# Spreads of tiles 5 and 6 on TensorE placed ahead of expert sums 3 and 4, and both tiles' dots ahead of the table's readings on VectorE

### Which function is being tuned?

```python
def peer_ffn(x, w_query, sub_keys, expert_u, expert_v):
    def chunk(xc):
        q = (xc @ w_query).reshape(PEER_CHUNK, PEER_HEADS, 2, PEER_KEY_DIM // 2)
        s = jnp.einsum('chpk,pnk->chpn', q, sub_keys).astype(jnp.float32)
        s1, i1 = lax.top_k(s[:, :, 0], PEER_TOPK)
        s2, i2 = lax.top_k(s[:, :, 1], PEER_TOPK)
        ...
        g = jax.nn.softmax(sc, axis=-1)
        u = expert_u[e]
        v = expert_v[e]
        a = jax.nn.gelu(jnp.einsum('cd,chkd->chk', xc, u).astype(jnp.float32))
        return jnp.einsum('chk,chkd->cd', (g * a).astype(xc.dtype), v)
```

### What does the change do?

On TensorE the spread of tile 5 moves ahead of the expert sum of tile 3, and the spread of tile 6 moves from behind the table's first two readings to a place ahead of the expert sum of tile 4 and of the last four entries of the table. On VectorE the dots of tile 6 move from behind `give(0)` to a place ahead of `look_givers(0)`. No instruction is added or removed, and GpSimd's and ScalarE's programs stay as they are.

```diff
             dots(4, 0)
             dots(5, 0)
+            dots(6, 0)
             look_givers(0); look_givers(1)
             give(0)
             for i in range(6, TILES):
-                dots(i, 0)
+                if i > 6:
+                    dots(i, 0)
                 if i in GIVERS:
                     dots(i, 1)
...
             spread(4, 0)
             enter_takers(TAKERS[0] + 4, TAKERS[0] + 8)
+            spread(5, 0)
             expert_sum(3)
             enter_takers(TAKERS[0] + 8, TAKERS[0] + 12)
-            spread(5, 0)
+            spread(6, 0)
             expert_sum(4)
             enter_takers(TAKERS[0] + 12, TILES)
             look_givers(0); look_givers(1)
             for i in range(6, TILES):
-                spread(i, 0)
+                if i > 6:
+                    spread(i, 0)
                 expert_sum(i - 1)
```

### What did one profiled run look like?

The page is one execution under the profiler, slowest core; times in us unless marked ns, Lnnn a source line. Parts: engine busy times, 40 slices in busy tenths (PEclk is TensorE's granted clock), DMA queues, the critical chain, the costliest instruction groups (busy, mean ns, idle before and its releaser), DMA issues.

```text
span 614.8 us, 6872 instructions; the slowest of 8 cores (609.0 to 614.8 us)
## 1 busy us (share of the span) xinstructions
PE 463.9 (75%) x2650; PEld 227.0 (37%) x2650; DVE 264.3 (43%) x484; ACT 156.0 (25%) x332; POOL 93.3 (15%) x139
## 2 busy tenths in 40 slices
PE   1939997799898889866558446657798788967766
PEld 0616553366465556532102002223274443321211
DVE  3604222262235746554000003253959897653435
ACT  4403112331226435431000003001463441110101
POOL 2400132000101002110000003020111222221120
PEclk9979999699999899887757666765679986575556
DMA  8999999999999999999999999999999999899994
GB/s 226 337 341 341 341 322 342 346 340 338 335 335 340 339 342 341 337 332 337 345 343 344 340 339 341 335 346 333 341 335 337 339 330 323 282 317 350 338 340 155
DMA packets 21605, 202.36 MB, mean 329 GB/s; under 512 B 2881, under 2 KB 3299, under 8 KB 4193
## 3 DMA queue, kind: packets, MB, share of 16 engines
q0 software_dynamic: 11376, 119.23, 56.8%
q1 hardware_dynamic: 10196, 82.68, 40.3%
HBM read 204.05 MB, written 0.26 MB: 332 GB/s over the span
## 4 chain that ended last, share of the span: by engine, by line
DMA 55%; PE 29%; DVE 6%; issue 4%; SPq 2%; ACT 2%; DVEq 0%; POOL 0%; POOLq 0%; ACTq 0%
DMA w_pair<-in_weights 46%; DMA uv_slot<-in_experts,expert_s 6%; PE kv L1378 6%; PE kv L1700 5%; PE mid L1718 4%; DVE junk L1231 4%; DMA uv_slot<-in_experts,last_rows 3%; PE kv L1387 3%; PE kv L1362 2%; PE side L1362 2%; PE mid L1397 1%; PE kv L1648 1%; PE side L1754 1%; PE turn L1362 1%; DVE w_lo L889 1%
## 5 line engine op out<-in xcount | busy, mean ns | idle before, releaser
L889 DVE TENSOR_TENSOR w_lo<-w_pair,w_hi 128x1024 fp32r<-128x1024 f32 x64 | 77.0, 1237 | 124.4 <-ACT w_hi L592 124.4
L1231 DVE CUSTOM_DVE_ANT_0 junk<-uv_slot,kv 128x1024 f32<-128x1024 f32 x84 | 98.9, 1218 | 70.9 <-DMA uv_slot<-in_experts,expert_s 35.8
L592 ACT ACTIVATE w_hi<-w_pair 128x1024 fp32r<-128x1024 f32 x64 | 65.6, 1052 | 126.7 <-DMA w_pair<-in_weights 123.4
L1378 PE MATMUL kv<-w_hi,tok_hi 128*128 128x512 f32 (+1 forms) x192 | 66.3, 428 | 5.2 <-ACT w_hi L592 5.1
L1378 PE MATMUL kv<-w_hi,tok_lo 128*128 128x512 f32 (+1 forms) x192 | 62.4, 407 | 0.0
L1387 PE MATMUL kv<-w_lo,tok_hi 128*128 128x512 f32 (+1 forms) x192 | 57.0, 406 | 4.1 <-DVE w_lo L889 3.8
L456 POOL DMA_DIRECT2D w_pair<-in_weights x36 | 19.5, 542 | 189.5 <-PE side L1362 70.1
L1700 PE MATMUL kv<-xp,sel_high 96*128 96x512 f32 x64 | 31.8, 612 | 17.1 <-DVE dot L1231 17.1
L1378 PEld LDWEIGHTS kv<-w_hi,tok_hi 128*128 128x128 f32 (+1 forms) x192 | 34.0, 189 | 28.6 <-issue 16.4
L817 ACT ACTIVATE act_t<-dot 128x1 f32<-128x1 f32 x42 | 12.3, 294 | 115.2 <-DVE dot L1231 115.2
L1387 PEld LDWEIGHTS kv<-w_lo,tok_hi 128*128 128x128 f32 (+1 forms) x192 | 34.8, 184 | 16.6 <-DVE w_lo L889 6.7
(11 more groups left out here) (281 smaller groups left out, 462.7 us busy)
## 6 DMA issues: line engine op xcount, KB each, us to landing
w_pair<-in_weights SPq DMA_DIRECT2D x44, 1024.0 KB, 20.5
w_pair<-in_weights POOLq DMA_DIRECT2D x36, 1024.0 KB, 18.9
w_pair<-in_weights SPq DMA_DIRECT2D x16, 2048.0 KB, 20.7
w_pair<-in_weights POOLq DMA_DIRECT2D x8, 2048.0 KB, 20.5
hid<-in_hid SPq DMA_DIRECT2D x4, 544.0 KB, 11.5
uv_slot<-in_experts,expert POOLq DMA_INDIRECT x16, 17.1
out_h<-out_sb SPq DMA_DIRECT2D x1, 256.0 KB, 2.0
rpb<-in_rpb SPq DMA_DIRECT2D x1, 224.0 KB
```

Source lines behind the costliest of these rows:

```text
L592: act.activation(w_hi[i % SPLITS][:], w_slot[n % RING][:, first:first + 1024], ACT.Copy).then_inc(ev["hi_ready"], 1)
L889: dve.tensor_tensor(w_lo[i % SPLITS][:], w_slot[n % RING][:, first:first + 1024], w_hi[i % SPLITS][:].bitcast(F32), ALU.subtract).then_inc ...
L1231: dve.tensor_tensor_reduce(junk[:, half], uv_of(i)[:, half], kv[:, half], 1.0, 0.0, ALU.mult, ALU.add, dot[:, n, b:b + 1]).then_inc(ev["do ...
L1378: ins = pe.matmul(kv[0:size, base + 512 * h:base + 512 * (h + 1)], tok[:, k, first:first + size], hi[:, 512 * h:512 * (h + 1)], start=k == ...
```

### How long did it take before?

| | before |
|---|---|
| time, median of 3 runs | 616.92 us |
| time of the profiled execution | 616.65 us |
| span of its slowest core (core 6) | 614.8 us |
| spans of the 8 cores | 609.0 to 614.8 us |
| granted TensorE clock, core 6 | 0.800 of full speed |
| TensorE matmul busy | 463.9 us (75%) |
| VectorE busy | 264.3 us (43%) |
| ScalarE busy | 156.0 us (25%) |
| GpSimd busy | 93.3 us (15%) |
| DMA, mean over the span | 329 GB/s |
| share of DMA in the chain that ended last | 55% |
| share of TensorE in it | 29% |

### Faster or slower?

New time over old: 1.0043, so close to no change.

| | before | changed |
|---|---|---|
| time, median of 22 runs each | 616.68 us (614.05 to 624.91) | 618.97 us (616.99 to 624.20) |
| ratio to before, 95% interval | | 1.0043 (1.0027 to 1.0059) |
| time of the profiled execution | 616.65 us | 619.03 us |
| span of its slowest core | 614.8 us (core 6) | 617.2 us (core 1) |
| spans of the 8 cores | 609.0 to 614.8 us | 609.1 to 617.2 us |

The kernel became 0.43% slower, a small loss but clear of noise. The page of its slowest core, core 1, shows next to nothing of it: the same 6872 instructions, TensorE busy for 464.6 us against 463.9, VectorE for 264.4 against 264.3.

What follows compares the result with a forecast made beforehand. DMA engines were taken to set the expert stage's end, with the change shifting the TensorE and VectorE chain: 1.2 us later table less about 0.6 us slack leaves 0.6 us; 616.9 + 0.5 = 617.4 us, range 614.2 to 620.5 us.

Steps and rivals of the forecast that it cites:

- the 0.5 us: Whole kernel: the later chain's 0.6 us, some of it lost in the noise, added to 616.9 us to give 617.4 us.
- The early dots of tile 6: VectorE before the table's first reading: two halves of 1.22 us fill 2.03 us idle; only about 0.6 us can be returned.
- From the given codes to the second dots: Codes at 465.70 us, then turn 0.64, ScalarE copy about 0.5, half spread 0.70; second dots possible at about 467.7 us.
- The spread of tile 6 delays the table: TensorE, busy 450 to 460 us: table about 1.2 us later, second dots of tile 6 0.6, sums 3 and 4 about 1.1.
- The later chain carries the 0.6 us on to the end: TensorE and VectorE chain, table to about 537 us: second dots' 0.6 us delay carries on, some lost in the noise.
- The DMA engines lose time only where a buffer comes free late: Expert stage: DMA sets the end, moving 281 GB/s from 520 to 530 us against about 340 in the stretches around it.
- Strongest way to the other side: TensorE reaches the table no later; 2.4 us of dots leave VectorE's chain, giving 614.5 us; faster by over 2%: chance 0.01.

### Why was the prediction right in direction and too small in size?

The prediction was 617.4 us, 0.5 us above the time before, within 614.2 to 620.5 us. Measured were 618.97 us against 616.68 us, or a ratio of 1.0043 (1.0027 to 1.0059), about 2.3 to 2.7 us. The direction was right and the time lay in the range, but the 0.5 us stood for another cause than the one that cost the time. That the sign came out right is thus luck.

**Main cause of the outcome.** The spread of tile 6 was moved out of the stretch in which TensorE reads the table and waits for the given codes, which VectorE works out from the readings. With it gone, TensorE's wait for the codes grew from 0.63 to 1.56 us, and on some cores the granted clock fell to the lower of its two levels (1.2 GHz) at 466 to 470 us: on none of eight cores before, on three and on six in the two traces of the changed kernel. On a core that stayed low for 6.8 us the next two readings took 3.62 us and not 1.89 us, the dots of tile 7 came 29.0 us after those of tile 3, against 26.5 us on the cores without a fall and 25.8 us before, and the core ended 4.1 us later than those without a fall, counted the same way (170.7 against 166.5 us; before 166.8 us). Four cores that stayed low for 3.4 us ended only 0.7 us later (167.2 us). Since the slowest core sets the time, two or three cores with the longer fall are enough. With eight spare matmuls (1.2 us) put into that wait and everything else as late as in the changed kernel, no core fell and the ratio to before was 1.0000 (0.9977 to 1.0023); the changed kernel took 618.68 us and this one 616.46 us on the same chip. The reverse was shown in the traces, though not in the time: with about 0.6 us of the same spread merely left out and nothing moved, all eight cores fell, and the ratio was 1.0020 (0.9989 to 1.0050). The Trainium skill, "TensorE: Matmul & The Clock Gate", section "What's actually happening", says that a gate sets the clock by how busy TensorE has been recently and that the clock has an idle state of 1.2 GHz and a busy state of 2.4 GHz. In this stretch the traces agree: the only levels are 0.5 and 1.0 of full speed, and falls came where work was moved or taken away and went where it was put back.

Point by point:

- *The early dots of tile 6 fill VectorE's 2.03 us of idle time ahead of the first reading, but return only about 0.6 us, because the second dots need the table.* Right that they return little, wrong in place and size. That idle time stayed at 2.01 us; what shrank was the wait of 3.62 us ahead of the dots of tile 5. From the given codes to the second dots the forecast counted 2.0 us. On cores that kept their clock the changed kernel took 2.36 us (0.68 us of it between the turn's end and the second spread, for a ScalarE copy of 0.59 us), where the kernel before had taken 2.57 us. So the slack returned was 0.2 us.
- *The spread of tile 6 delays the table by about 1.2 us, the second dots of tile 6 by 0.6 us, and sums 3 and 4 by 1.1 us.* The second dots came 0.7 us later on the five cores of the first trace that kept their clock, but by two errors that cancel: the first reading came 0.95 us later and not 1.2 us, and 0.2 us came back and not 0.6 us. The gathers behind both sums started 0.9 us later.
- *The later chain carries the 0.6 us on to the end.* This step failed. The seven cores of the changed kernel without a fall started the dots of tile 7 0.7 us later than before and yet ended 166.5 us after the dots of tile 3, where the kernel before took 166.8 us. With the spare matmuls behind the table's first two readings, or in the wait for the codes, the table and the second dots were just as late, and the ratios were 0.9983 (0.9958 to 1.0008) and 1.0000 (0.9977 to 1.0023). With the matmuls in the wait, the lag over the kernel before was 0.8 us at the dots of tile 12 and none at those of tile 14 (means of the cores). In that stretch four of its cores kept the upper clock without a break until about 512 us, where no core of the kernel before kept it beyond 509 us. Whether this made up the lag was not tested.
- *The whole effect of a moved piece of work is its duration.* This stood behind the sum without being said. The prediction priced what 1.28 us of spread cost in the place where they went to, and nothing for what they did in the place that they left. The term that was missing is worth about 2.2 us (618.68 - 616.46).
- *The DMA engines lose time only where a buffer comes free late, from 520 to 530 us, with about 340 GB/s around it.* The dip is longer than that: the slowest core before moved 281 GB/s from 520 to 530 us, 290 from 530 to 540 and 310 from 540 to 550, and its clock was at the lower level from 516 to 536 us.
- *Strongest way to the other side: the spreads fit where TensorE is held up anyway, which would have given 614.5 us.* It didn't happen: ahead of the table's last entry TensorE ran without a gap in the changed kernel too, but for a wait of 0.4 us on four of the sixteen cores.

Three things stay open. First, moving both sums back ahead of their spreads, which made the gathers behind them 1.2 us earlier, gave 1.0013 (0.9986 to 1.0040), and this time alone doesn't clear the later buffers as a cause; what clears them is that both kernels with spare matmuls, and the cores without a fall, had their sums late and lost nothing. Second, why one core falls and its neighbour doesn't, with the same waits of 1.56 and 0.68 us, was not found. Third, the cores with the longer fall also had the clock low for longer between 496 and 545 us (24 to 31 us in sum, the others 17 to 25 us), and so had the slowest core before (31 us); whether the first fall brings on the second low stretch was not tested.

### What carries over to other kernels?

Work on TensorE that looks free, because the engine waits anyway, may be what holds its clock. Before moving it out of a stretch with short waits, look at the granted clock and the busy time of that stretch on every core, and price the matmuls behind it at the lower level as a case of its own. A forecast that comes out near the time can still rest on errors that cancel, so check each term in the trace. When a small loss shows up in no engine's busy time, compare the cores of one execution with each other: those that lost and those that didn't are the experiment already run.

### What did the runs show of the hardware that was not expected?

- In the two traces of the changed kernel the longest single wait of TensorE ahead of a fall was 1.56 us, followed by one of 0.68 us. The clock then stayed at the lower level for 3.4 us on four cores and for 6.8 us on five, and on core 1 it was still there in the window from 468 to 472 us, in which TensorE was busy for 3.93 of 4 us. The length of the wait alone doesn't decide: seven cores with the same waits kept their clock.
- The cores that spent 3.4 us at the lower level ended 0.7 us later than the cores of the same kernel without a fall, those that spent 6.8 us there 4.1 us later. The latter also had more of the low clock after 496 us, so the two can't be held apart.
- Leaving out work made the kernel no faster (1.0020, 0.9989 to 1.0050), and eight matmuls without any use saved 2.2 us against the same kernel without them.
- Identical programs on eight cores split: in one execution of the changed kernel the readings behind the wait took 3.62 us on one core and 1.89 us on another.
- Ahead of the expert stage a third level of the clock was granted in some traces: with the spread of tile 5 alone moved, cores 0 and 5 had 0.81 of full speed from 60 to 110 and from 130 to 200 us, with TensorE busy all the time. In the expert stage no trace has it.
